# A six-slot ring for the late modulation weights, placed clear of the first three stream tiles

**Profiler page.** The page is one execution under the profiler, slowest core; times in us unless marked ns, Lnnn a source line. Parts: engine busy times, 40 slices in busy tenths (PEclk is TensorE's granted clock), DMA queues, the critical chain, the costliest instruction groups (busy, mean ns, idle before and its releaser), DMA issues.

```text
span 3706.5 us, 70795 instructions
## 1 busy us (share of the span) xinstructions
PE 3437.9 (93%) x27016; PEld 3012.0 (81%) x27016; DVE 2548.9 (69%) x3422; ACT 1889.6 (51%) x2511; POOL 5.6 (0%) x17
## 2 busy tenths in 40 slices
PE   6986887979999899999999999999999899999998
PEld 3863775859999766788888888888899899998898
DVE  3676667555555447799999999998657655557555
ACT  3333131224343434588888788777434644445643
POOL 0000000000000000000000000000000000000000
PEclk8987998989999999899999999999999999999999
DMA  5224203015545411499999999998454255554354
GB/s 198 95 91 157 79 12 146 4 63 187 181 151 183 160 63 45 178 357 362 358 366 361 360 362 365 362 362 322 156 184 148 97 182 183 163 182 136 107 183 158
DMA packets 199351, 723.29 MB, mean 195 GB/s; under 512 B 21889, under 2 KB 25473, under 8 KB 198785
## 3 DMA queue, kind: packets, MB, share of 16 engines
q1 hardware_dynamic: 198576, 714.01, 54.3%
q0 software_dynamic: 592, 6.69, 0.5%
HBM read 719.57 MB, written 1.05 MB: 194 GB/s over the span
## 4 chain that ended last, share of the span: by engine, by line
PE 84%; DVE 11%; ACT 3%; issue 1%; SPq 1%; DMA 1%; DVEq 0%; POOL 0%; ACTq 0%
PE ps L306 23%; PE ps L307 23%; PE ps L308 23%; PE ps L1450 1%; PE ps L526 1%; PE ps L1717 1%; PE ps L1734 1%; PE ps L1447 1%; PE ps L1441 1%; PE ps L2050 1%; PE ps L1999 1%; DVE tt L1537 1%; PE ps L2069 1%; DVE w_lo L269 1%; DVE rs L536 1%
## 5 line engine op out<-in xcount | busy, mean ns | idle before, releaser
L269 DVE TENSOR_TENSOR w_lo<-w_raw,w_hi 128x1024 fp32r<-128x1024 f32 x529 | 647.2, 1225 | 723.8 <-ACT w_hi L265 720.6
L265 ACT ACTIVATE w_hi<-w_raw 128x1024 fp32r<-128x1024 f32 x529 | 558.6, 1058 | 801.0 <-PE ps L308 750.3
L306 PE MATMUL ps<-a_hi,w_hi 128*128 128x256 f32 (+1 forms) x3000 | 897.2, 299 | 67.3 <-DVE a_lo L553 24.5
L2135 DVE TENSOR_TENSOR mlo<-mraw,mhi 128x1024 fp32r<-128x1024 f32 x726 | 877.2, 1223 | 91.7 <-ACT mhi L2131 62.8
L307 PE MATMUL ps<-a_lo,w_hi 128*128 128x256 f32 (+1 forms) x3000 | 897.1, 299 | 0.0
L308 PE MATMUL ps<-a_hi,w_lo 128*128 128x256 f32 (+1 forms) x3000 | 894.6, 298 | 0.0
L2131 ACT ACTIVATE mhi<-mraw 128x1024 fp32r<-128x1024 f32 x726 | 770.5, 1062 | 181.0 <-PE ps L308 149.0
L306 PEld LDWEIGHTS ps<-a_hi,w_hi 128*128 128x128 f32 x3000 | 578.7, 193 | 93.2 <-issue 51.4
L308 PEld LDWEIGHTS ps<-a_hi,w_lo 128*128 128x128 f32 x3000 | 573.0, 191 | 16.0
L307 PEld LDWEIGHTS ps<-a_lo,w_hi 128*128 128x128 f32 x3000 | 573.2, 191 | 15.7 <-issue 0.5
L306 PE MATMUL ps<-mhi,x_hi 128*128 128x512 f32 x968 | 395.8, 409 | 1.9 <-DVE mlo L2135 1.9
(11 more groups left out here) (497 smaller groups left out, 4474.4 us busy)
## 6 DMA issues: line engine op xcount, KB each, us to landing
mraw<-wexp SPq DMA_DIRECT2D x726, 512.0 KB, 5.3
w_raw<-wstream SPq DMA_DIRECT2D x529, 512.0 KB, 3.3
ada_late<-wada SPq DMA_DIRECT2D x80, 512.0 KB, 6.2
ada_raw<-wada SPq DMA_DIRECT2D x16, 512.0 KB, 9.2
bia<-bias POOLq DMA_DIRECT2D x1, 4096.0 KB, 13.5
con<-consts SPq DMA_DIRECT2D x1, 1824.0 KB, 16.0
conb<-constsb POOLq DMA_DIRECT2D x1, 1224.0 KB, 8.1
hT<-ctxT SPq DMA_DIRECT2D x1, 1024.0 KB, 11.6
```

Source lines behind the costliest of these rows:

```text
L265: nc.scalar.activation(whi[:, slot, :], raw[:, slot, :], ACT.Copy).then_inc(hi_ready.sem, 1)
L269: nc.vector.tensor_tensor(wlo[:, slot, :], raw[:, slot, :], whi[:, slot, :].bitcast(F32), ALU.subtract).then_inc(lo_ready.sem, 1)
L306: nc.tensor.matmul(out, lhs[0], rhs[0], start=start, stop=False, skip_group_check=skip)
L2135: nc.vector.tensor_tensor(mlo[:, slot, :], mraw[:, rslot, :], mhi[:, slot, :].bitcast(F32), ALU.subtract).then_inc(lo_ready.sem, 1)
```

**Old kernel.**

- median of 3 runs: 3709.08 us (3708.25 to 3715.77)
- the profiled execution: 3708.25 us, span 3706.5 us
- PE (matmul) busy: 3437.9 us, 93%
- DVE busy: 2548.9 us, 69%
- ACT busy: 1889.6 us, 51%
- `ada_late<-wada`: 80 loads of 512 KB, median 6.2 us from issue to landing

**Computes.**

```python
# first block; ada comes from silu(c) and silu(c_ctx)
ada = silu(cond) @ w_ada[l] + b_ada[l]          # 6 vectors of 1024 for each layer: "wada", 96 tiles of 512 KB
z   = modulate(rms_norm(h), shift, scale) @ mix_w_in     # "w_in", 27 stream tiles
y   = rwkv7 and mamba scans, forward and backward        # no stream tiles are used here
h   = h + gate * (concat(y_rw, y_mb) @ mix_w_out)        # "w_out", 8 stream tiles
...
```

**Patch.** The ring of the late modulation tiles has six slots and lies over `w_hi` and `w_lo` alone, so the three raw slots stay free. The loads of the first three tiles of `w_out` move ahead of the late modulation loads, and SyncE no longer waits for all 20 quads before it goes on with the stream. The order of work of the other engines stays.

```diff
-ADA_RING = 8
+ADA_RING = 6
...
-        ada_late = sb("ada_late", [P, ADA_RING, 1024], at=ring0 + 4096)
+        ada_late = sb("ada_late", [P, ADA_RING, 1024], at=ring0 + 4096 * RING)
...
-            first = BASE["w_out"]
+            first = BASE["w_out"] + RING
             repeat(sp, first, RING, tile, first=RING)
             sp_ada_late(sp)
-            sp.wait_ge(S("ada_used").sem, ADA_LATE // 4)
```

**Estimate beforehand.** It took the kernel, where the change acts, as bound by latency in short chains between VectorE, ScalarE and TensorE. 4.5 + 7 + 7, about +19 us on 3709, gave 3728 us, range 3714 to 3739.

**Outcome.** Change in run time: +1.1%.

The changed kernel takes 3751.19 us (median of 4 runs, 3749.1 to 3753.46) against 3710.14 us before: a ratio of 1.0107, 95% interval 1.0094 to 1.012, about 41 us slower. The profiled execution has a span of 3744.7 us against 3706.5 us, 38.2 us more. In both kernels the quads are numbered 0 to 19 here, in the order in which TensorE reads them; quads 2g and 2g + 1 make group g.

A forecast was written before the change was run, and what follows sets the result against it.

The forecast's parts named there:

- The early loads and the dropped wait buy nothing: At the w_out loads: the first tiles are already 159 us early, so dropping the wait takes nothing off the path.
- With six slots every odd quad, and then every later one, waits for a load issued when its predecessor ends; about 4.5 us: In the late modulation ring: each such quad lacks two tiles until the one before is done, about 4.5 us each.
- Groups 1 and 2 have slack: Between the first group and the context preparation: the waits of these groups were given no cost in the sum.
- A quad takes 1.8 us at full clock or 3.6 us at half, so a period from quad to quad is 6.3 to 8.1 us: In the context preparation: with the load wait, six quads from about 349 us end near 389 us.
- +4.5 for the first group, +7 and +7 for the preparations, 19 in all: Added time: 4.5 us in the first group, 7 in the context and 7 in the latent preparation, about 19 us.
- The strongest way to no slowdown: In both preparations: minimum load times, mostly full clock, periods about 5.5 us, hidden behind VectorE; only the first group costs, 3713 us.

**Why the prediction was wrong, with the mechanism right.**

**Main cause.** The ring of six slots makes the kernel slower. With the ring cut from eight to six slots and nothing else changed, it took 3749.69 us against 3712.22 us beside it, 37.5 us more; the whole change took 3749.06 us against 3712.87 us, 36.2 us more. TensorE reads four tiles per step (a quad, two of which make a group) and frees all four at its end, so six slots hold one quad and half of the next. The missing two tiles are issued only when the quad before is done, and TensorE waits for their round trip at 15 of the 20 quads, idle for 4.8 to 5.6 us where nothing else lies in between; with the waits of its weight loads these add up to 135.0 us, where they were 44.1 us. In that idling its granted clock stays at or falls to half, so most quads behind it take 3.6 us.

**Point by point.** The prediction was about +19 us on 3709 us, from these steps.

- *The early loads and the dropped wait buy nothing.* No run speaks against it. The first w_out tiles were issued 159 us ahead of their first use already. One early load with eight slots gave a ratio of 0.9999 (0.9987 to 1.001), and the ring size alone gave the whole loss. All three early loads, or the dropped wait alone, were not tried with eight slots.
- *With six slots every odd quad, and then every later one, waits for a load issued when its predecessor ends; about 4.5 us.* Right in mechanism, and nearly in size. The chain shows 4.3 to 4.75 us for the load that ends the wait. The Trainium skill, page "DMA: Bandwidth & Descriptors", section "Anatomy of one DMA — SWDGE (gpsimd) path", gives a fixed part of about 2.0 us and a part by bytes over 436 GB/s, fitted for another issuing path than SyncE's. By that fit an estimate is 3.2 us for one tile of 512 KB and 4.4 us for two behind each other. The loads measured here, 3.5 to 3.6 us with one tile missing and 4.3 to 4.75 us with two, agree with it within 0.4 us.
- *Groups 1 and 2 have slack.* Right to within a microsecond or two: from behind the first group to the first quad of the context preparation the changed kernel lost 0.4 us. Part of that was balanced: a weight load of 256 KB (`gup`), on the path there, took 6.62 us instead of 4.33, while the matmuls L1180 (L1181 of before) took 3.71 us instead of 5.20.
- *A quad takes 1.8 us at full clock or 3.6 us at half, so a period from quad to quad is 6.3 to 8.1 us, the sums being made with about its middle, 7.2 us.* This is the step that failed. Periods were 8.3 to 8.9 us, but for one of 7.3. Two terms were mis-sized. The larger is the quad: 13 of the 14 in the preparations took 3.4 to 3.7 us in the chain, at a granted clock of 0.50 to 0.55, where the forecast used about 2.7 us. It had taken the mix of clocks of the kernel before, where a quad took 1.9 us or 3.1 to 3.6 us, and held it fixed, though the waits between the quads were to grow. The smaller is the wait: between the end of a quad and the start of the load that ends the wait lie about 0.4 us, in which SyncE issues the first of the two loads, so TensorE was idle for 4.8 to 5.2 us inside a group instead of 4.5.
- *+4.5 for the first group, +7 and +7 for the preparations, 19 in all.* Measured 6.9, 13.0 and 14.7 us. The first group shows both terms plainly: a load of 4.54 us, 0.4 us ahead of it, and a second quad of 3.68 instead of 1.8 us. In the preparations the sums themselves were loose: the forecast let the modulation work end at 393 and 603 us, where the next step had started at 387.00 and 597.63 us, which gives 6 and 5.4 us and not 7 each, so about 16 us in all, further from what came. The eight quads of the latent preparation took 62.3 us where 53 were forecast; by the figures above some 6 us of that difference is the quads and 3 us the waits (an estimate: eight quads with a sum of 27.8 us against eight of 2.7, seven waits of 4.9 against 4.5). Before the change the quads ended a few microseconds ahead of VectorE, on which the next step waited. That slack is subtracted once from a sum of six or eight periods, so an error of 1 to 1.5 us in each period, small against the sum, goes in full into the result and doubled it.
- *The strongest way to no slowdown: periods of about 5.5 us, mostly at full clock, 3713 us.* It did not come: the shortest period in the preparations was 7.3 us, and both preparations came out from behind VectorE.

**How much is the clock.** In the changed kernel, three idle matmuls put into each of six waits ahead of an odd quad, that is, 2.8 to 4.0 us of work in place of idling, made five of those six quads take 1.92 us (the sixth 3.3 us). The kernel became 10.2 us faster by medians, 3749.06 to 3738.88 us, while the wait for the load remained. So about 10 us of the changed kernel's time hang on the half clock in these six places alone. That is not the same as what the change added, as two of these six quads took 3.64 us before the change too. For that there is an estimate from the two profiles: in the first group and the two preparations the matmuls of the quads took 54.6 us after against 44.5 us before, 10.1 us of the 34.6 us lost there. The rest is chiefly the waits for loads. A run without any half-clock quads was not to be had this way: with one idle matmul ahead of the even quads too and two ahead of the odd ones, the kernel took 3747.99 us, as the columns ahead of the even quads then took 3.6 instead of 1.95 us in most places, and they and the fill together outlasted the load.

The Trainium skill, page "TensorE: Matmul & The Clock Gate", section "Part 1: The HAM clock gate (the "warmup" mystery)", says that the throttled state is the default and that activity releases it; the 1.92 us quads behind filled waits and the 3.62 us ones behind empty waits agree. The even quads are less plain: in the changed kernel they follow on columns at full clock (1.95 us) and an idle time of 1.7 to 2.1 us only, and still mostly take 3.64 us at a granted clock of 0.50.

**Latency or bytes.** With seven slots the load took 3.5 to 3.6 us for one missing tile against 4.3 to 4.75 for two, and TensorE was idle for 3.6 to 3.8 us against 4.8 to 5.2, so most of each wait is the round trip and not the transfer. The kernel took 3734.72 us, 22 us more than before, with an interval that doesn't by itself shut out a loss in proportion to the slots.

**Open.** The 2.2 us that the profiled execution had lost before the first late quad lie in matmuls ahead of the change's first action (L585, 586 of before, 9.94 us against 8.78; L665, 666 of before, 4.70 against 3.68), with a granted clock of 0.79 against 0.85 from 36 to 80 us. Other profiles of edited kernels, and one more of the changed kernel, show 0 to 2.5 us there. That this is the granted clock of the opening and no effect of the change is argued, not shown.

**What to carry to other kernels.**

Count a ring in units of what is released at once: a ring that holds one and a half of them has no lookahead for the second half, and each unit then pays a whole load round trip, here about 5.0 us of idling for two tiles, when one alone costs 3.6. Before giving slots away, ask what the freed memory buys where it is used: here a load that was already 159 us early. And when a new wait is put between short bursts of TensorE, price the bursts at half clock, here 3.6 instead of 1.9 us, not at what they cost when they followed each other closely.

**What the runs showed of the hardware.**

- Useless work made the kernel faster: three idle matmuls of 128 x 512 in each of six waits of about 5 us took 10.2 us off, since in five of the six places the quad behind ran in 1.92 us instead of 3.5 to 3.6.
- A small load took longer when loads of the ring were issued next to it. In the changed kernel the last refill of the ring is issued until 335.3 us, next to the `gup` load (256 KB) of GpSimd at 335.0 us, on which TensorE waits. It took 6.62 us from issue to landing there, 6.4 to 7.2 us in the other profiles with six slots, 5.35 us with seven and 4.33 us before, where it was issued at 327.3 us, 6.5 us after the last refill load (320.8 us). The stretches around the issue (length, PE busy, granted clock, DMA share, GB/s), first before the change, then after:

```profile
325.00:330.00 5.00, 0.00 (x0) 0.50 1.03 406
330.00:335.00 5.00, 3.33 (x16) 0.50 0.14 55
```

```profile
330.00:335.00 5.00, 3.64 (x16) 0.55 0.46 171
335.00:340.00 5.00, 0.00 (x0) 0.80 0.95 365
```

The DMA engines were nearly full in the five microseconds with its issue or right behind it in both kernels (shares of 1.03 and 0.95), before the change with refills issued earlier that were still moving. So sharing alone does not tell the two apart; that the refills issued right beside it cost the extra 2.3 us is a guess from these rows and was not tested.
